# Gating stage of a streaming trunk: u and the mixing laid out as token rows, products turned in blocks and by transfers

## The chip, the cores and the metric

One core of one Trainium2 chip runs the whole program. The metric is the device time of one execution in microseconds (us), as the median of several. Its engines work at the same time and meet at semaphores: PE (TensorE, matrix products), DVE (VectorE), ACT (ScalarE), POOL (GpSimd) and SP (SyncE, which here only issues transfers).

## What is computed

Six sublayers on 384 tokens (256 of a prompt, 8 streams of 16 new ones) of width 1024: FFN, gated linear attention, FFN, FFN, spatial gating, FFN. The change is in the gating sublayer:

```python
z = gelu(x @ w_in + b_in)                  # (384, 1024) @ (1024, 6144)
u, v = split(z, 2)                         # 3072 channels each
v = layer_norm(v, ln_g, ln_b)              # also an output for the sample tokens
mixed = einsum('gts,bnsgc->bntgc', tril(w_s), v) + b_s   # 4 groups of 768 channels, 128 positions
y = (u * mixed) @ w_out                    # (384, 3072) @ (3072, 1024)
```

## The kernel before

Tokens are three tiles of 128 (t = 0, 1 prompt, 2 sample), so every product is written with tokens either on the 128 partitions ("rows") or along the free axis ("columns"). Every fp32 product of a weight is made of three fp32r matmuls: high by high, high by low, low by high. Weights stream through SBUF in chunks of 128x2048 (1 MB): SP loads chunk n into one of two `raw` buffers once chunk n-2 is split, ACT rounds it into `whi` (`round_chunk`, L505, four slots), DVE subtracts to get `wlo` (`split_chunk`, L828), PE uses both. The order of the chunks and of all work on each engine is written out by hand, engine by engine, and each engine takes its instructions strictly in that order.

The gating sublayer has two stages. First v: six column blocks of 512, three token tiles each, as rows (`rows_group`: the token tile is the stationary operand, 512 weight columns move; L1405 to L1407), a bias, gelu, and statistics on DVE. Then the gating stage, which is what changes. Its loop runs over twelve steps of 256 channels. u is made as columns (`cols_tile`: 128 weight columns are stationary, the 384 tokens move; L1456 to L1458). `normalise(i)` on DVE (L1186) and `affine(i)` on POOL (L1328, L1331) finish the LayerNorm of 256 channels of v, and `load_ln` (L1321) fetches gain and shift. `mix` (L1704) multiplies v, as the stationary operand, by the turned 128x128 mixing matrix in plain fp32, which PE runs as two passes. DVE adds the mixing bias from a broadcast tile (L1226) and multiplies by u (L1235); ACT rounds the product (L809), POOL subtracts for the low part (L1361). Because everything is in columns, these tiles are at once the stationary operands of the output product (`down`, L1466 to L1468), which leaves its sums in banks 0 to 5; `tail` runs the last three chunks token tile by token tile. The FFN sublayers keep their products as rows instead: DVE multiplies (L904) and turns each 32x32 block in place (L911), 16 transfers by SP put the blocks where they belong (L425), ACT and DVE make the high and low parts (L648, L1019).

## Time and profile before

| | |
|---|---|
| median of 3 runs | 2086.18 us (2085.77 to 2086.69) |
| the profiled execution's own time | 2086.31 us |
| its span, first to last instruction | 2084.2 us |
| PE / DVE / ACT / POOL busy | 2074.9 / 965.1 / 711.9 / 156.6 us |
| granted TensorE clock | 1.000 |
| gating stage on PE, first u matmul to last of the tail | 1465.5 to 1684.4 us of the span |

The table is read so: the span is what one execution of the program takes between its first and last instruction, 2.1 us less than its measured time; busy times are sums over instructions, and PE's matmuls overlap each other, so that the start-to-start distance of two is shorter than the duration of one. A line number like L1456 is that of the kernel's source; a helper's line stands for all its callers.

### The profile page before, as it was taken

The page shows a single profiled execution, that of the slowest core. Times are in us where ns is not written, and L with a number is a line of the kernel's source. Part 1 is how long each engine was busy: PE and PEld are TensorE (multiplying, and loading weights), DVE is VectorE, ACT ScalarE, POOL GpSimd, SP SyncE. Part 2 cuts the span into 40 slices and gives each one's busy share as a digit, 9 for nine tenths or more (in the row PEclk, how much of TensorE's full clock was granted, in tenths as well). Part 3 has the DMA queues.
Part 4 walks back from the last instruction along what each step waited for, and adds up shares of the span by engine and source line. Part 5 has one row for each costly group of instructions (what it writes and reads, how often), then busy time and mean ns, then how long its engine had stood idle before and what let it go on. Part 6 is the DMA issues. An engine that isn't in the chain of part 4 may idle for free.

```text
span 2084.2 us, 23626 instructions
## 1 busy us (share of the span) xinstructions
PE 2074.9 (100%) x9688; PEld 1738.4 (83%) x9688; DVE 965.1 (46%) x984; ACT 711.9 (34%) x790; POOL 156.6 (8%) x159
## 2 busy tenths in 40 slices
PE   9999999999999999999999999999999999999998
PEld 7888888898788888888888888888999888888887
DVE  6433344636654444436443343465644464433334
ACT  5322322454333322224322233343333343322232
POOL 0000000002200000000000000010544400000000
PEclk9999999999999999999999999999999999999999
DMA  6554444464445444435444444444434335444442
GB/s 206 170 174 136 136 138 156 125 196 147 146 123 191 136 145 151 155 121 162 140 161 140 142 159 153 157 144 153 164 119 134 136 105 168 148 150 161 137 136 86
DMA packets 188608, 307.90 MB, mean 148 GB/s; under 512 B 16419, under 2 KB 88355, under 8 KB 188374
## 3 DMA queue, kind: packets, MB, share of 16 engines
q1 hardware_dynamic: 181926, 291.68, 42.6%
q0 software_dynamic: 4016, 13.67, 2.1%
q8 instruction: 77, 1.26, 0.2%
q10 hardware_dynamic: 2560, 1.05, 0.2%
q14 instruction: 29, 0.24, 0.0%
HBM read 273.31 MB, written 7.86 MB: 135 GB/s over the span
## 4 chain that ended last, share of the span: by engine, by line
PE 98%; DMA 1%; issue 1%; POOL 0%; DVE 0%; ACT 0%; DVEq 0%; POOLq 0%; ACTq 0%
PE bank L1407 19%; PE bank L1406 19%; PE bank L1405 19%; PE bank L1466 10%; PE bank L1467 10%; PE bank L1468 10%; PE bank L1456 2%; PE bank L1458 2%; PE bank L1457 2%; PE bank L1704 1%; PE bank L1390 1%; DMA gla_state_sample<-s_sb 1%; PE bank L1417 0%; PE bank L1555 0%; PE bank L1556 0%
## 5 line engine op out<-in xcount | busy, mean ns | idle before, releaser
L828 DVE TENSOR_TENSOR wlo_sb<-raw_sb,whi_sb 128x2048 fp32r<-128x2048 f32 x243 | 550.6, 2276 | 530.4 <-ACT whi_sb L505 530.3
L1405 PE MATMUL bank<-whi_sb,xhi_sb 128*128 128x512 f32 x1704 | 663.8, 390 | 0.0
L1407 PE MATMUL bank<-whi_sb,xlo_sb 128*128 128x512 f32 x1704 | 663.0, 389 | 0.0
L1406 PE MATMUL bank<-wlo_sb,xhi_sb 128*128 128x512 f32 x1704 | 662.9, 389 | 0.0
L505 ACT ACTIVATE whi_sb<-raw_sb 128x2048 fp32r<-128x2048 f32 x243 | 456.7, 1905 | 542.2 <-PE bank L1407 355.4
L1407 PEld LDWEIGHTS bank<-whi_sb,xlo_sb 128*128 128x128 f32 x1704 | 319.9, 188 | 66.3
L1406 PEld LDWEIGHTS bank<-wlo_sb,xhi_sb 128*128 128x128 f32 x1704 | 319.9, 188 | 66.0
L1405 PEld LDWEIGHTS bank<-whi_sb,xhi_sb 128*128 128x128 f32 x1704 | 319.9, 188 | 66.0
L1466 PE MATMUL bank<-whi_sb,hhi_sb 128*128 128x512 f32 x768 | 299.0, 389 | 0.0
L1468 PE MATMUL bank<-whi_sb,hlo_sb 128*128 128x512 f32 x768 | 298.8, 389 | 0.0
L1467 PE MATMUL bank<-wlo_sb,hhi_sb 128*128 128x512 f32 x768 | 298.8, 389 | 0.0
L1468 PEld LDWEIGHTS bank<-whi_sb,hlo_sb 128*128 128x128 f32 x768 | 144.2, 188 | 29.9
L1466 PEld LDWEIGHTS bank<-whi_sb,hhi_sb 128*128 128x128 f32 x768 | 144.2, 188 | 29.8
L1467 PEld LDWEIGHTS bank<-wlo_sb,hhi_sb 128*128 128x128 f32 x768 | 144.2, 188 | 29.8
L1019 DVE TENSOR_TENSOR hlo_sb<-moved_sb,hhi_sb 128x512 fp32r<-128x512 f32 x96 | 60.9, 686 | 224.8 <-ACT hhi_sb L648 224.8
L904 DVE TENSOR_TENSOR rows_g_sb<-bank,rows_g_sb 128x512 f32<-128x512 f32 x96 | 66.3, 691 | 196.7 <-PE bank L1407 196.7
L637 ACT ACTIVATE rows_g_sb<-bank 128x512 f32<-128x512 f32 x84 | 50.0, 595 | 263.9 <-PE bank L1407 263.5
L648 ACT ACTIVATE hhi_sb<-moved_sb 128x512 fp32r<-128x512 f32 x96 | 54.0, 623 | 238.5 <-DMA moved_sb<-turned_sb 238.3
L1261 POOL TENSOR_TENSOR rstd_y_sb<-mean_y_sb,minus_half_sb 128x1 f32<-128x1 f32 x18 | 9.9, 548 | 1538.4 <-DVE mean_y_sb L840 1538.4
L1456 PE MATMUL bank<-xhi_sb,whi_sb 128*128 128x384 f32 x256 | 86.1, 336 | 0.0
L1458 PE MATMUL bank<-xhi_sb,wlo_sb 128*128 128x384 f32 x256 | 85.7, 335 | 0.0
L1457 PE MATMUL bank<-xlo_sb,whi_sb 128*128 128x384 f32 x256 | 85.6, 334 | 0.0
(167 smaller groups left out, 1423.6 us busy)
## 6 DMA issues: line engine op xcount, KB each, us to landing
raw_sb<-ffn_w_up SPq DMA_DIRECT2D x64, 1024.0 KB, 5.6
raw_sb<-ffn_w_down SPq DMA_DIRECT2D x64, 1024.0 KB, 4.9
raw_sb<-ffn_w_gate SPq DMA_DIRECT2D x62, 1024.0 KB, 5.3
raw_sb<-sgu_w_in SPq DMA_DIRECT2D x24, 1024.0 KB, 5.0
moved_sb<-turned_sb SPq DMA_DIRECT2D x448, 48.0 KB, 2.0
raw_sb<-sgu_w_out SPq DMA_DIRECT2D x12, 1024.0 KB, 4.9
raw_sb<-gla_w_in SPq DMA_DIRECT2D x11, 1024.0 KB, 5.2
raw_sb<-gla_w_out SPq DMA_DIRECT2D x4, 1024.0 KB, 5.6
```

Source lines behind the costliest of these rows:

```text
L505: act.activation(whi[:, n % NSLOT, filled(n)], raw[:, n % NRAW, filled(n)], ACT.Copy).then_inc(w_hi, 1)
L828: dve.tensor_tensor(wlo[:, n % NSLOT, filled(n)], raw[:, n % NRAW, filled(n)], whi[:, n % NSLOT, filled(n)].bitcast(F32), ALU.subtract).th ...
L904: dve.tensor_tensor(rows_g[:, t, :], bank[:, :], rows_g[:, t, :], ALU.mult).then_inc(rows_prod, 1)
L1405: pe.matmul(out, xhi[:, k, tokens(t)], w_hi_part, start=k == 0, stop=False)
L1406: pe.matmul(out, xhi[:, k, tokens(t)], w_lo_part, start=False, stop=False)
L1407: mm = pe.matmul(out, xlo[:, k, tokens(t)], w_hi_part, start=False, stop=k == DK - 1)
L1456: pe.matmul(out, w_hi_part, xhi[:, k, :], start=k == 0, stop=False)
L1457: pe.matmul(out, w_hi_part, xlo[:, k, :], start=False, stop=False)
L1458: mm = pe.matmul(out, w_lo_part, xhi[:, k, :], start=False, stop=k == DK - 1)
L1466: pe.matmul(out, hi[:, tokens(t)], w_hi_part, start=start, stop=False)
L1467: pe.matmul(out, hi[:, tokens(t)], w_lo_part, start=False, stop=False)
L1468: done.append(pe.matmul(out, lo[:, tokens(t)], w_hi_part, start=False, stop=stop))
```

## The change

u is made as rows like v and the FFN products: six blocks c of 512 channels, three tiles t each, in banks 6 and 7. Its bias is no longer a per-partition operand of the gelu but a broadcast row tile `u_rows`, fetched by POOL for each block and added by DVE (`add_u`). The mixing takes the turned matrix as the stationary operand and 512 channels of v as the moving one; a block that spans two groups is two pieces (`mix_pieces`: blocks 1 and 4). Its bias now varies along partitions, so one instruction adds it from PSUM and multiplies by u (`mixed_u`). The product is in rows; DVE turns its 32x32 blocks into the place of v, which is free by then, and 16 transfers per block on SP move them (`move_u`; half of the last block's are ACT's), after which ACT and DVE make the high and low parts (`hi_u`, `lo_u`). POOL no longer subtracts, and stores v of the sample block by block. The order of the weight chunks becomes u(c+1), u(c+1), out(2c-2), out(2c-1). The FFN's semaphores `last_in` are merged into one.

The core of the diff (removed lines are in the kernel above):

```diff
-    def u_chunk(i):
-        return 2 * VB + (i if i < 2 else 2 * (i - 1))
+    def u_chunk(c):
+        return 2 * VB + (4 * c - 2 if c else 0)
     def out_chunk(i):
-        return 2 * VB + (3 + 2 * i if i < UB - 2 else 2 * (UB - 2) + 2 + i - (UB - 2))
+        return u_chunk(i // 2 + 1) + 2 + i % 2 if i < UB - 2 else 2 * VB + 2 * UB - 2 + i - (UB - 2)
+    def mix_pieces(c):
+        size = HALF // SPATIAL
+        ends = [at for at in range(size, HALF, size) if c * BANK < at < (c + 1) * BANK] + [(c + 1) * BANK]
+        return [((c * BANK if i == 0 else ends[i - 1]), end, (end - 1) // size) for i, end in enumerate(ends)]
+    def products_to(c, t):
+        return sum(NT * len(mix_pieces(i)) for i in range(c)) + (t + 1) * len(mix_pieces(c))
...
+        def u_turns(c, q, r, first, last):
+            target = moved_first if c == 0 else v[:, :, half(c - 1)]
+            return (target[32 * q:32 * q + 32, first:last, r * P:(r + 1) * P],
+                    v[32 * r:32 * r + 32, first:last, c * BANK + q * P:c * BANK + (q + 1) * P])
+        def u_moved_rows(c, t):
+            rows = moved_first[:, t, :] if c == 0 else v[:, t, half(c - 1)]
+            return rows.rearrange("p (r k i) -> p k r i", r=4, k=4)
...
+                    def move_u(c, first, last, signal, quarters=range(4)):
+                        sp.wait_ge(u_turned, NT * c + last)
+                        if c > 0:
+                            sp.wait_ge(u_lo, NT * c)
+                        for q in quarters:
+                            for r in range(4):
+                                to, rows = u_turns(c, q, r, first, last)
+                                sp.dma_start(to, rows).then_inc(signal, 16)
+                    load_wide(n0 + u_chunk(0), w_in, 0)
+                    load_wide(n0 + u_chunk(1), w_in, BANK)
+                    load_out(0)
+                    load_out(1)
+                    move_u(0, 0, NT, u_moved)
+                    for c in range(1, VB - 1):
+                        load_wide(n0 + u_chunk(c + 1), w_in, (c + 1) * BANK)
+                        load_out(2 * c)
+                        move_u(c, 0, NT, u_moved)
+                        load_out(2 * c + 1)
+                    load_out(UB - 2)
+                    load_out(UB - 1)
+                    move_u(VB - 1, 0, 1, u_moved, range(2))
+                    move_u(VB - 1, 1, NT, u_last, range(2))
             for t in range(NT):
...
+                    def gelu_u(c, t):
+                        act.wait_ge(u_add, NT * c + t + 1)
+                        act.activation(u_act[:, t, :], u_act[:, t, :], ACT.Gelu).then_inc(u_gelu, 1)
+                    def hi_u(c, first=0, last=NT):
+                        if (c, last) == (VB - 1, NT):
+                            act.wait_ge(u_last, 256)
+                        else:
+                            act.wait_ge(u_moved, 256 * (c + 1))
+                        if c > 0:
+                            act.wait_ge(u_lo, NT * c)
+                        if c >= 2:
+                            act.wait_ge(down_mm, down0[b] + 2 * c - 2)
+                        for t in range(first, last):
+                            act.activation(hhi[:, c % 2 * 4:c % 2 * 4 + 4, tokens(t)].rearrange("p k (r i) -> p k r i", i=32),
+                                           u_moved_rows(c, t), ACT.Copy).then_inc(u_hi, 1)
...
+                    for c in range(VB):
+                        if c > 0:
+                            round_chunk(n0 + out_chunk(2 * c - 2))
+                            round_chunk(n0 + out_chunk(2 * c - 1))
+                        gelu_u(c, 0)
+                        if c > 0:
+                            hi_u(c - 1)
+                        gelu_u(c, 1)
+                        gelu_u(c, 2)
+                        if 0 < c < VB - 1:
+                            round_chunk(n0 + u_chunk(c + 1))
+                            round_chunk(n0 + u_chunk(c + 1) + 1)
+                    round_chunk(n0 + out_chunk(UB - 2))
+                    act.wait_ge(u_lo, NT * (VB - 1))
+                    move_u(0, 1, u_moved)
+                    round_chunk(n0 + out_chunk(UB - 1))
+                    hi_u(VB - 1, 0, 1)
+                    move_u(1, NT, u_last)
+                    hi_u(VB - 1, 1, NT)
...
+                    def add_u(c, t):
+                        dve.wait_ge(u_rows_in, 16 * (c + 1))
+                        dve.wait_ge(ut_mm, NT * c + t + 1)
+                        if c > 0:
+                            dve.wait_ge(u_turned, NT * (c - 1) + t + 1)
+                        dve.tensor_tensor(u_act[:, t, :], banks[6 + t % 2][:, :], u_rows[:, :], ALU.add).then_inc(u_add, 1)
+                    def mixed_u(c, t):
+                        bank = banks[t] if c == 0 else banks[7 - t % 2]
+                        dve.wait_ge(u_gelu, NT * c + t + 1)
+                        dve.wait_ge(mix_mm, NT * c + t + 1)
+                        for begin, end, g in mix_pieces(c):
+                            at = slice(begin - c * BANK, end - c * BANK)
+                            column = t // NP * SPATIAL + g
+                            dve.scalar_tensor_tensor(u_act[:, t, at], bank[:, at], mix_bias[:, column:column + 1], u_act[:, t, at],
+                                                     ALU.add, ALU.mult).then_inc(u_prod, 1)
+                        dve.wait_ge(u_prod, products_to(c, t))
+                        if t == NP:
+                            dve.wait_ge(v_stored, 16 * (c + 1))
+                        dve.transpose(v[:, t, half(c)].rearrange("p (q k i) -> p k q i", q=4, k=4), u_act[:, t, :])\
+                           .then_inc(u_turned, 1)
+                    def lo_u(c, first=0, last=NT):
+                        for t in range(first, last):
+                            dve.wait_ge(u_hi, NT * c + t + 1)
+                            low, high = (buf[:, c % 2 * 4:c % 2 * 4 + 4, tokens(t)].rearrange("p k (r i) -> p k r i", i=32)
+                                         for buf in (hlo, hhi))
+                            dve.tensor_tensor(low, u_moved_rows(c, t), high.bitcast(F32), ALU.subtract).then_inc(u_lo, 1)
+                    for c in range(VB):
+                        add_u(c, 0)
+                        add_u(c, 1)
+                        if c > 0:
+                            lo_u(c - 1)
+                            split_chunk(n0 + out_chunk(2 * c - 2))
+                            split_chunk(n0 + out_chunk(2 * c - 1))
+                        add_u(c, 2)
+                        if c < VB - 1:
+                            normalise(2 * c + 2)
+                            normalise(2 * c + 3)
+                        mixed_u(c, 0)
+                        if c == VB - 1:
+                            split_chunk(n0 + out_chunk(UB - 2))
+                        elif c > 0:
+                            split_chunk(n0 + u_chunk(c + 1))
+                        mixed_u(c, 1)
+                        mixed_u(c, 2)
+                        if c == VB - 1:
+                            lo_u(c, 0, 1)
+                            split_chunk(n0 + out_chunk(UB - 1))
+                            lo_u(c, 1, NT)
+                        elif c > 0:
+                            split_chunk(n0 + u_chunk(c + 1) + 1)
             boundary(LAST)
...
+                    def load_u_rows(c):
+                        pool.dma_start(u_rows[:, :], a["sgu_b_in"][j:j + 1, c * BANK:(c + 1) * BANK].to_broadcast([P, BANK]))\
+                            .then_inc(u_rows_in, 16)
+                    pool.wait_ge(xt_mm, 6 * b + 6)
+                    load_u_rows(0)
+                    for c in range(VB):
+                        affine(2 * c)
+                        affine(2 * c + 1)
+                        pool.wait_ge(ln_done, 2 * c + 2)
+                        if c > 0:
+                            pool.wait_ge(v_stored, 16 * c)
+                        pool.dma_start(outs["sgu_v_sample"][j].rearrange("b l c -> (b l) c")[:, half(c)], v[:, NP, half(c)])\
+                            .then_inc(v_stored, 16)
+                        if c > 0:
+                            pool.wait_ge(u_add, NT * c)
+                            load_u_rows(c)
+                    pool.wait_ge(v_stored, 16 * VB)
             boundary(LAST)
...
+                    def mix(c, t):
+                        pe.wait_ge(ln_done, 2 * c + 2)
+                        bank = banks[t] if c == 0 else banks[7 - t % 2]
+                        if c > 0:
+                            pe.wait_ge(*((u_add, NT * c + t + 2) if t < 2 else (u_prod, products_to(c, 0))))
+                        for begin, end, g in mix_pieces(c):
+                            at = slice(begin - c * BANK, end - c * BANK)
+                            mm = pe.matmul(bank[:, at], w_turned[:, t // NP, g, :], v[:, t, begin:end], start=begin == c * BANK,
+                                           stop=end == (c + 1) * BANK, skip_group_check=True)
+                        mm.then_inc(mix_mm, 1)
+                    for c in range(VB):
+                        for t in range(NT):
+                            if c == 1 and t < 2:
+                                pe.wait_ge(u_add, NT - t)
+                            if c > 1 and t < 2:
+                                pe.wait_ge(u_prod, products_to(c - 1, t + 1))
+                            if t == 2:
+                                pe.wait_ge(u_add, NT * c + 1)
+                            rows_group(b, n0 + u_chunk(c), t, banks[6 + t % 2][:, :], fresh=False).then_inc(ut_mm, 1)
+                        if c == 0:
+                            pe.wait_ge(v_add, NT * VB)
                             for t in range(NT):
...
+                                mix(c, t)
+                            continue
+                        mix(c, 0)
+                        pe.wait_ge(u_lo, NT * c)
+                        down(n0 + out_chunk(2 * c - 2), h_tiles(2 * c - 2), c == 1)
+                        mix(c, 1)
+                        mix(c, 2)
+                        if c < VB - 1:
+                            down(n0 + out_chunk(2 * c - 1), h_tiles(2 * c - 1), False)
                     def before_sgu(t, c):
...
+                        if c == 1:
+                            pe.wait_ge(u_lo, NT * (VB - 1) + t + 1)
...
```

**DVE** at the end of the LayerNorm statistics and the start of the gating stage. `ln_var` is the last of the statistics. Before:

```order
L1209 TENSOR_SCALAR ln_var_sb<-ln_mean_var_sb 128x3 [waits ln_aggr]
L828 TENSOR_TENSOR wlo_sb<-raw_sb,whi_sb 128x2048 [waits w_hi] x2
L1186 TENSOR_SCALAR v_sb<-v_sb,ln_mean_var_sb,ln_rstd_sb 128x256 [waits ln_pow]
L1186 TENSOR_SCALAR v_sb<-v_sb,ln_mean_var_sb,ln_rstd_sb 128x256 x5
L828 TENSOR_TENSOR wlo_sb<-raw_sb,whi_sb 128x2048 [waits w_hi,ws_in]
L1226 TENSOR_TENSOR mixed_sb<-bank,b_spatial_sb 128x256 [waits mix_mm]
L1226 TENSOR_TENSOR mixed_sb<-bank,b_spatial_sb 128x128
L1226 TENSOR_TENSOR mixed_sb<-bank,b_spatial_sb 128x256 [waits mix_mm]
L1226 TENSOR_TENSOR mixed_sb<-bank,b_spatial_sb 128x128
L1235 TENSOR_TENSOR mixed_sb<-mixed_sb,u_act_sb 128x384 [waits mix_out,u_gelu] x2
```

After; `u_act` is the tile of u, `u_rows` its bias:

```order
L1266 TENSOR_SCALAR ln_var_sb<-ln_mean_var_sb 128x3 [waits ln_aggr]
L885 TENSOR_TENSOR wlo_sb<-raw_sb,whi_sb 128x2048 [waits w_hi] x2
L1243 TENSOR_SCALAR v_sb<-v_sb,ln_mean_var_sb,ln_rstd_sb 128x256 [waits ln_pow]
L1243 TENSOR_SCALAR v_sb<-v_sb,ln_mean_var_sb,ln_rstd_sb 128x256 x5
L1278 TENSOR_TENSOR u_act_sb<-bank,u_rows_sb 128x512 [waits ut_mm,u_rows_in] x3
L1243 TENSOR_SCALAR v_sb<-v_sb,ln_mean_var_sb,ln_rstd_sb 128x256 x6
L1287 SCALAR_TENSOR_TENSOR u_act_sb<-bank,mix_bias_sb,u_act_sb 128x512 [waits mix_mm,u_gelu]
L1292 STREAM_TRANSPOSE v_sb<-u_act_sb 128x4x4x32 [waits u_prod]
L1287 SCALAR_TENSOR_TENSOR u_act_sb<-bank,mix_bias_sb,u_act_sb 128x512 [waits mix_mm,u_gelu]
L1292 STREAM_TRANSPOSE v_sb<-u_act_sb 128x4x4x32 [waits u_prod]
L1287 SCALAR_TENSOR_TENSOR u_act_sb<-bank,mix_bias_sb,u_act_sb 128x512 [waits mix_mm,u_gelu]
L1292 STREAM_TRANSPOSE v_sb<-u_act_sb 128x4x4x32 [waits v_stored,u_prod]
```

The first instruction that reads a u matmul's bank is now L1278, behind six normalising instructions; before, ACT read it (its gelu).

**SP's queue** in the middle of the gating stage, two steps before:

```order
L358 DMA raw_sb<-sgu_w_out 128x2x1024 [waits w_lo]
L358 DMA raw_sb<-sgu_w_in 128x8x256 [waits w_lo]
L358 DMA raw_sb<-sgu_w_out 128x2x1024 [waits w_lo]
L358 DMA raw_sb<-sgu_w_in 128x8x256 [waits w_lo]
L358 DMA raw_sb<-sgu_w_out 128x2x1024 [waits w_lo]
```

and one block after, where `v_sb<-v_sb` are the transfers that move turned blocks:

```order
L377 DMA raw_sb<-sgu_w_in 128x4x512 [waits w_lo] x2
L377 DMA raw_sb<-sgu_w_out 128x2x1024 [waits w_lo]
L513 DMA v_sb<-v_sb 32x3x128 [waits u_lo,u_turned]
L513 DMA v_sb<-v_sb 32x3x128 x15
L377 DMA raw_sb<-sgu_w_out 128x2x1024 [waits w_lo]
L377 DMA raw_sb<-sgu_w_in 128x4x512 [waits w_lo] x2
```

Sixteen small transfers now stand between the loads of out(2c) and out(2c+1).

**POOL** from the statistics' end, before:

```order
L1328 TENSOR_TENSOR v_sb<-v_sb,ln_rows_sb 128x3x256 [waits ln_norm,ln_in1]
L1331 TENSOR_TENSOR v_sb<-v_sb,ln_rows_sb 128x3x256 [waits ln_gain]
L1321 DMA ln_rows_sb<-sgu_ln_g 128x256 [waits ln_done]
L1321 DMA ln_rows_sb<-sgu_ln_b 128x256
L1361 TENSOR_TENSOR ulo_sb<-mixed_sb,uhi_sb 128x384 [waits u_hi] x2
L1328 TENSOR_TENSOR v_sb<-v_sb,ln_rows_sb 128x3x256 [waits ln_norm,ln_in0]
```

and after, where `u_rows_sb<-sgu_b_in` fetches the bias of block 1 (the first block's is fetched ahead of all this):

```order
L1440 DMA sgu_v_sample<-v_sb 128x512 [waits ln_done]
L1401 TENSOR_TENSOR v_sb<-v_sb,ln_rows_sb 128x3x256 [waits ln_norm,ln_in0]
L1404 TENSOR_TENSOR v_sb<-v_sb,ln_rows_sb 128x3x256 [waits ln_gain]
L1394 DMA ln_rows_sb<-sgu_ln_g 128x256 [waits ln_done]
L1394 DMA ln_rows_sb<-sgu_ln_b 128x256
L1401 TENSOR_TENSOR v_sb<-v_sb,ln_rows_sb 128x3x256 [waits ln_norm,ln_in1]
L1404 TENSOR_TENSOR v_sb<-v_sb,ln_rows_sb 128x3x256 [waits ln_gain]
L1394 DMA ln_rows_sb<-sgu_ln_g 128x256 [waits ln_done]
L1394 DMA ln_rows_sb<-sgu_ln_b 128x256
L1440 DMA sgu_v_sample<-v_sb 128x512 [waits v_stored,ln_done]
L1429 DMA u_rows_sb<-sgu_b_in 128x512 [waits u_add]
L1401 TENSOR_TENSOR v_sb<-v_sb,ln_rows_sb 128x3x256 [waits ln_norm,ln_in0]
```

The subtractions are gone from POOL's order, and a bias load stands behind each pair of affines.

## Rows read from the trace of the kernel before

**Rows 1.** The page: busy time by engine, and the chain that ended last.

```profile
PE 2074.9 (100%) x9688; PEld 1738.4 (83%) x9688; DVE 965.1 (46%) x984; ACT 711.9 (34%) x790; POOL 156.6 (8%) x159
...
PE 98%; DMA 1%; issue 1%; POOL 0%; DVE 0%; ACT 0%; DVEq 0%; POOLq 0%; ACTq 0%
```

**Rows 2.** One gating period in a window: us, then busy (and count) by engine, clock, DMA.

```profile
1521.00:1539.00 18.00, 18.00 (x97) 16.38 (x97) 7.64 (x11) 5.74 (x7) 8.65 (x6) 1.00 0.41 131
```

**Rows 3.** PE in order of time, gating stage: start us, us, engine, line, operation.

```profile
1465.54 0.33 PE L1456 MATMUL bank<-xhi_sb,whi_sb 128*128 128x384 f32 x1
...
1478.05 0.33 PE L1456 MATMUL bank<-xhi_sb,whi_sb 128*128 128x384 f32 x1
...
1482.21 1.77 PE L1704 MATMUL bank<-w_turned_sb,v_sb 128*128 128x128 f32 x12
1483.75 0.44 PE L1456 MATMUL bank<-xhi_sb,whi_sb 128*128 128x384 f32 x1
...
1494.49 0.40 PE L1466 MATMUL bank<-whi_sb,uhi_sb 128*128 128x512 f32 x1
...
1499.94 0.39 PE L1466 MATMUL bank<-whi_sb,uhi_sb 128*128 128x512 f32 x1
```

**Rows 4.** Groups by form, PE: busy us and mean ns of one, pipelining included.

```profile
L1466 PE MATMUL bank<-whi_sb,hhi_sb 128*128 128x512 f32 x768 | 299.0, 389 | 0.0
...
L1704 PE MATMUL bank<-w_turned_sb,v_sb 128*128 128x128 f32 x144 | 21.1, 283 | 0.1
...
L1417 PE MATMUL bank<-raw_sb,x_cols_sb 128*128 128x512 f32 x16 | 7.3, 599 | 0.1
```

**Rows 5.** DVE in order of time: normalising, beside POOL and without it.

```profile
1475.22 5.17 DVE L1186 TENSOR_SCALAR v_sb<-v_sb,ln_mean_var_sb,ln_rstd_sb 128x256 f32<-128x256 f32 x6
...
1506.40 1.05 DVE L1186 TENSOR_SCALAR v_sb<-v_sb,ln_mean_var_sb,ln_rstd_sb 128x256 f32<-128x256 f32 x3
```

**Rows 6.** POOL in order of time, the same stretch.

```profile
1476.41 1.89 POOL L1328 TENSOR_TENSOR v_sb<-v_sb,ln_rows_sb 128x768 f32<-128x768 f32 x1 [2.57 <-DVE v_sb L1186]
1478.38 1.86 POOL L1331 TENSOR_TENSOR v_sb<-v_sb,ln_rows_sb 128x768 f32<-128x768 f32 x1
1480.53 0.62 POOL L1321 DMA_DIRECT2D ln_rows_sb<-sgu_ln_g  x1 [0.30 <-POOL v_sb L1331]
1481.16 0.55 POOL L1321 DMA_DIRECT2D ln_rows_sb<-sgu_ln_b  x1
```

**Rows 7.** DVE in order of time, an FFN block: product, transpose, low parts.

```profile
1075.89 0.69 DVE L904 TENSOR_TENSOR rows_g_sb<-bank,rows_g_sb 128x512 f32<-128x512 f32 x1 [0.71 <-PE bank L1407]
...
1077.25 2.25 DVE L828 TENSOR_TENSOR wlo_sb<-raw_sb,whi_sb 128x2048 fp32r<-128x2048 f32 x1
...
1100.68 1.90 DVE L1019 TENSOR_TENSOR hlo_sb<-moved_sb,hhi_sb 128x512 fp32r<-128x512 f32 x3 [7.40 <-ACT hhi_sb L648]
```

**Rows 8.** SP's queue in order of time, the same FFN block.

```profile
1088.23 10.23 SPq L425 DMA_DIRECT2D moved_sb<-turned_sb  x16
1098.51 1.14 SPq L358 DMA_DIRECT2D raw_sb<-ffn_w_up  x2
```

**Rows 9.** ACT in order of time, the same FFN block.

```profile
1100.01 1.68 ACT L648 ACTIVATE hhi_sb<-moved_sb 128x512 fp32r<-128x512 f32 x3 [9.45 <-DMA moved_sb<-turned_sb]
1103.84 1.92 ACT L505 ACTIVATE whi_sb<-raw_sb 128x2048 fp32r<-128x2048 f32 x1 [2.15 <-DMA raw_sb<-ffn_w_up]
```

**Rows 10.** DMA issues: operation and count, KB each, median us to landing.

```profile
raw_sb<-ffn_w_gate SPq DMA_DIRECT2D x62, 1024.0 KB, 5.3
...
raw_sb<-sgu_w_out SPq DMA_DIRECT2D x12, 1024.0 KB, 4.9
...
ln_rows_sb<-sgu_b_in POOLq DMA_DIRECT2D x6, 256.0 KB, 4.4
```

**Rows 11.** DVE at the stage's end: the next FFN's first split, then its normalised tokens.

```profile
1665.03 2.29 DVE L828 TENSOR_TENSOR wlo_sb<-raw_sb,whi_sb 128x2048 fp32r<-128x2048 f32 x1 [0.80 <-ACT whi_sb L505]
...
1672.26 1.42 DVE L870 SCALAR_TENSOR_TENSOR z_sb<-x_sb,rstd_x_sb,g_pre_sb 128x512 f32<-128x512 f32 x2 [0.72 <-POOL rstd_x_sb L1261]
```

More of the change, by code:

```diff
@@ L202, in build_trunk @@
         moved_in = [sem(f"moved_in{q}") for q in range(4)]
-        last_in = [sem(f"last_in{q}") for q in range(4)]
+        last_in = sem("last_in")
         h_hi = sem("h_hi")
@@ L416, in _, with move @@
                         load_small()
-                    def move(c, first, last, signal, quarters=range(4)):
+                    def move(c, first, last, signals, quarters=range(4)):
                         at = ALL * ffn_no[b] + NT * c
@@ L446, in _ @@
                             load_down(2 * c + 1)
-                            move(c, 1, NT, last_in, range(2))
+                            move(c, 1, NT, [last_in] * 4, range(2))
                 if kind == "gla":
@@ L639, in hi_h @@
                     def hi_h(c, first=0, last=NT):
-                        for q in range(4):
-                            if (c, last) == (FC - 1, NT):
-                                act.wait_ge(last_in[q], 64 * (f + 1))
-                            else:
+                        if (c, last) == (FC - 1, NT):
+                            act.wait_ge(last_in, 256 * (f + 1))
+                        else:
+                            for q in range(4):
                                 act.wait_ge(moved_in[q], 64 * (FC * f + c + 1))
@@ L811, in _, with move_u @@
+                    def move_u(first, last, signal):
+                        act.wait_ge(u_turned, NT * (VB - 1) + last)
+                        for q in range(2, 4):
+                            for r in range(4):
+                                to, rows = u_turns(VB - 1, q, r, first, last)
+                                act.dma_start(to, rows).then_inc(signal, 16)
                     for n in range(2, 4):
                         round_chunk(n0 + 2 * VB + n)
-                    for i in range(UB):
-                        gelu_u(i)
-                        if i < UB - 1:
-                            round_chunk(n0 + u_chunk(i) + NSLOT)
-                        if i > 0:
-                            hi_u(i - 1)
-                        if 2 <= i < UB - 1:
-                            round_chunk(n0 + out_chunk(i - 2) + NSLOT)
@@ L1496, in tail, with h_tiles @@
                             turn_x(b + 1, 0)
+            def h_tiles(i):
+                return [(hhi[:, (2 * i + k2) % 8, :], hlo[:, (2 * i + k2) % 8, :]) for k2 in range(2)]
             pe.wait_ge(warm_set, 2)
@@ L1693, in _ @@
                     pe.wait_ge(ws_done, 2)
-                    def mix(i):
-                        pe.wait_ge(ln_done, i + 1)
-                        for j in range(2):
-                            c = 2 * i + j
-                            g = c * SPATIAL // (HALF // P)
-                            pe.wait_ge(u_gelu, min(c + 3, 2 * UB))
-                            if i == UB - 1:
-                                pe.wait_ge(mix_out, 2 * c - 2)
-                            for t in range(NT):
-                                mm = pe.matmul(banks[6 + j][:, tokens(t)], v[:, t, c * P:(c + 1) * P],
-                                               w_turned[:, t // NP, g, :], start=True, stop=True)
-                            mm.then_inc(mix_mm, 1)
```

145 lines of the change are left out of this document (28 added, 117 removed).

## The prediction, made before the changed kernel ran

> **What bounds the kernel now.** The page is read first: PE is busy for the whole span, and the chain of waits that ended last lies on PE for 98% [rows 1]. So a microsecond counts only where PE's own stream gets shorter or has to wait. Then one period of the gating stage in the table of windows: 18.00 us of 18 with PE busy, at a granted clock of 1.00, with DVE at 7.64, ACT at 5.74 and POOL at 8.65 us [rows 2]. The other engines have slack in sum; what matters below is their order. Third, PE in order of time gives the price of a matmul as the distance between starts: 24 matmuls of 384 columns from 1478.05 to 1482.21 are 173.3 ns each, 24 of 512 from 1494.49 to 1499.94 are 227.1 ns [rows 3], against 160 and 213.3 ns at one column per cycle of 2.4 GHz. So each costs about 13.5 ns beside its columns.
>
> **PE's own stream.** u: 24 tiles of 24 matmuls were 576 x 173.3 ns = 99.8 us; 18 groups of 24 are 432 x 227.1 = 98.1 us. Gain 1.7 us.
>
> The Trainium skill (TensorE: Matmul & The Clock Gate, section "Back-to-back issue gap") gives columns over 2.4 plus 2.5 ns for a warm matmul alone; with that, 144 matmuls fewer would save an estimated 0.36 us. The trace disagrees by its 13.5 ns, so the sum goes by the trace.
>
> Mixing: twelve steps of 12 fp32 passes, each 1482.21 to 1483.75, 1.54 us [rows 3], are 18.5 us; a short wait for the gelu's bank is in it. A wide fp32 pass of this operand size is not in the stage, but one of 512 columns lasts 599 ns in the first FFN's first group [rows 4]. A 512-column fp32r matmul lasts 389 ns there at a distance of 227, so 162 ns of a duration overlap; that makes 437 ns a pass. 6 blocks x 3 tiles x 2 passes are 36 x 437 = 15.7 us, and the two split blocks add 12 starts, 0.1 us. Gain 2.7 us. The output product is unchanged. Together **-4.4 us**, if nothing waits. Its bounds are -3 (fp32 passes at 480 ns) and -5.
>
> **Block 0: the third tile.** PE fills banks 6 and 7 with tiles 0 and 1 and needs bank 6 again for tile 2. Before, ACT's gelu emptied it at once. Now `add_u(0,0)` does, and on DVE it stands behind both `normalise` calls. These ran from 1475.22 and took 5.17 us, to 1480.39 [rows 5]; nothing ahead of them changes. The first u matmul started at 1465.54 [rows 3], so tile 2 is wanted at 1465.54 + 48 x 0.227 = 1476.4. It starts after 1480.3 + 0.7 (an add of this size took 0.69 [rows 7]) = 1481.0. **+4.6 us**; between 1.5 (the six unhindered, see next) and 5.
>
> Why six took 5.17: three alone took 1.05 [rows 5]. POOL's affine started at 1476.41 and 1478.38 [rows 6], and the fifth and sixth ended with it. DVE and POOL hold each other up. I take 5.17 for every six beside an affine, 2.0 as the other bound. I take it too that a split, which also runs SBUF to SBUF, is held, that adds and products out of PSUM are not, and that the transpose, SBUF to SBUF, is not (the other case is a rival below).
>
> The Trainium skill (GPSIMD Engine Reference, section "Key points") names whom POOL contends with: VectorE instructions in a two-port mode or with two SBUF inputs. The trace agrees for the normalising. By the rule a transpose, with its one input, would be free; no row here shows one beside POOL.
>
> **Block 1: the bias row.** `load_u_rows(1)` stands on POOL behind affine(2) and (3). Tile 2 ends at 1486.4, its add at 1487.2, three normalisings at 1488.3. An affine is 1.85 + 1.85, its loads with their gap 1.5 [rows 6], twice, and the store 0.6: issue at 1488.3 + 10.4 + 0.6 = 1499.3. Such a load lands 4.4 us later [rows 10], the add takes 0.7: 1504.4. PE, after mixing (2.7 us) at 1489.2 and two tiles, wants bank 6 at 1500.1. **+4.3 us** (0 to 6).
>
> **Block 1: the first output product.** `down(0)` needs block 0's products moved, rounded and split. DVE: 1487.2 + 5.2 normalising, then three pairs of product and transpose of 1.36 each (1075.89 to 1077.25 [rows 7]): 1496.5. SP's 16 transfers start at 1088.23 and ACT's first high part at 1100.01 [rows 8, 9]: 11.8 us. The third low part ends 2.6 us after that (1102.58 [rows 7]), `split_chunk(out 0)` 2.3 later: 1513.2. PE is there at 1504.4 + 5.45 + 0.9 = 1510.8. **+2.4 us**.
>
> **Blocks 2 to 5: a cycle that is longer than PE's work.** D is the start of a block's first `down`. PE from D to the next: 36 matmuls of output product twice (16.4), mixing 2.65, three u tiles 16.35: 35.4 us. The others, from D: split of out(2c-1) 2.2; add 0.7; six normalisings 5.2 beside POOL, to D+8.1; first pair, to D+9.5; split of u(c+1), held by POOL's second affine (D+9.2 to 11.05), to D+13.3; two pairs, to D+16.1. SP then issues 16 transfers, 10.28 us until the next load goes out (1088.23 to 1098.51 [rows 8]): D+26.4. That load is out(2c+1); it lands 4.9 later [rows 10] and **ACT stands waiting for it** ahead of everything else: its rounding (1.9 [rows 9]), `gelu_u` 0.6, `hi_u`. First high part after 0.67, three low parts 1.9, split of out(2c) 2.3 [rows 7, 9, 11]: D+38.6. 3.2 us of PE idle in each of four blocks, **+12.8 us**. With normalisings at 2.0 and the split not held it would be D+34: no wait. With transposes held as well, 1.5 more each.
>
> **The end.** In block 5, nothing is normalised; ACT rounds out 10 (load wanted at D, rounded D+6.9), issues 8 transfers at some 0.64 us, rounds out 11, makes the high part: low part at D+15.2. PE, after one `down`, two mixings and 2.7 us of tail, wants it at D+12.8. **+2.4 us**. The next FFN's first chunk is queued on SP behind these transfers: SP's last eight go from D+11.9 to D+17.1, landing 5.3 [rows 10], rounding 1.9, split 2.3: D+26.6. From that split's end to the first normalised tokens it was 5.7 us (1667.32 to 1673.0 [rows 11]); PE wants to turn them at D+30.2 and has them at D+32.3. **+2.1 us** (0 to 4).
>
> **At nothing.** ACT's gelu without a bias operand, the fewer bias instructions, the loss of POOL's subtractions: off PE's path, cover as in [rows 2]. The same bytes of weights move. The merged `last_in` changes no wait's time.
>
> **Sum.** 4.6 + 4.3 + 2.4 + 12.8 + 2.4 + 2.1 = 28.6 of waiting, less 4.4: +24.2 us on the profiled execution's own 2086.31 (span 2084.2 and 2.1 around it; the median of the runs is 2086.18, 0.1 less). I predict **2110 us**.
>
> **Rivals.**
> *The cycle is covered* (0.15). DVE is not held in blocks 2 to 5, so that D+34 holds and PE never waits there. For it: POOL loses its 12 pairs of subtractions. Against: [rows 5] show the hold with no subtraction running. The first-block and end waits stay, 15.8 - 4.4 = +11.4: 2097.7.
> *Transposes are held too* (0.13). Three more holds of up to 1.85 in block 0 and one or two per block: 4 x 1.5 + 3.5, +9.5 on the forecast: 2120. For it: they are SBUF to SBUF, as the normalising. Against: it streams one operand, in whole 32x32 blocks.
> *No wait decides: faster* (0.05). Its place is the third tile of block 0, its point DVE's arrival at `add_u(0,0)` before 1475.7. Only if that and the cycle come out covered does PE keep its 4.4 us: 2081.9. Against it: 1480.39 in [rows 5] with the same instructions ahead.
> *The change does nothing* (0.02): gains and waits cancel, 2086; this takes a total wait of 4.4, as much as the first alone.
> The forecast, 2103 to 2117 by itself, has 0.65.
>
> **Range and chances.** From the covered cycle to held transposes with a little beside each: 2096 to 2124. A measurement of this kernel tells about 0.2%, 4.2 us, from no change. Faster 0.05, same 0.02, slower 0.93.
>
> **What would show it.** In the changed kernel's trace: PE idle before the third u tile of block 0 near 1476, released by DVE's L1278; before the third tile of block 1, by DVE's bias add whose wait ends with the landing of `u_rows`; 2 to 4 us before the first matmul of the first `down` in each of blocks 1 to 5, released by DVE's split or `lo_u`; ACT idle before the rounding of an out chunk, until its DMA. The distance of the D's near 38.6 us. Mixing passes near 437 ns apart. It would be wrong if SP's 16 transfers took much less than 10 us there, or the chunk behind them landed sooner.

## The result, and the profile after

The changed kernel takes 2115.73 us (median of 4 runs, 2114.58 to 2117.36) against 2086.09 (4 runs, 2085.77 to 2086.69): a ratio of 1.0142, with a 95% interval of 1.013 to 1.0154. The forecast was 2110, range 2096 to 2124: right in its sign, and within its range, 5.7 us low. The profiled execution took 2114.58 us, 28.3 more than that of before; 28.0 of them arise between the first u matmul and the next FFN's first one (1465.30 to 1712.09 us, against 1465.54 to 1684.35 before). What follows accounts for the profiled execution; the median lies 1.2 us above it, and no trace shows why.

The page of the changed kernel: busy time by engine, then the chain that ended last.

```profile
PE 2078.5 (98%) x9448; PEld 1716.0 (81%) x9448; DVE 1002.6 (47%) x989; ACT 707.9 (34%) x778; POOL 128.3 (6%) x146
...
PE 92%; DVE 3%; issue 2%; DMA 1%; SPq 1%; POOL 1%; ACT 0%; DVEq 0%; POOLq 0%; ACTq 0%
```

Against [rows 1], PE's share of the chain has fallen from 98% to 92%, and DVE (3%), SP's queue (1%) and POOL (1%) are on it. PE in order of time shows where: the rows before and behind the idle stretches (the bracket is the idle time and what ended it).

```profile
1475.96 0.39 PE L1483 MATMUL bank<-whi_sb,xlo_sb 128*128 128x512 f32 x1
1480.70 0.50 PE L1481 MATMUL bank<-whi_sb,xhi_sb 128*128 128x512 f32 x1 [4.36 <-DVE u_act_sb L1278]
...
1506.93 0.80 PE L1481 MATMUL bank<-whi_sb,xhi_sb 128*128 128x512 f32 x1 [5.38 <-DVE u_act_sb L1278]
...
1553.38 0.47 PE L1542 MATMUL bank<-whi_sb,hhi_sb 128*128 128x512 f32 x1 [2.04 <-DVE wlo_sb L885]
...
1593.25 0.47 PE L1542 MATMUL bank<-whi_sb,hhi_sb 128*128 128x512 f32 x1 [4.35 <-DVE wlo_sb L885]
...
1683.68 0.50 PE L1542 MATMUL bank<-whi_sb,hhi_sb 128*128 128x512 f32 x1 [0.96 <-DVE hlo_sb L1300]
...
1702.50 0.33 PE L1466 MATMUL bank<-consts_sb,z_sb 128*128 128x128 f32 x1 [3.52 <-DVE z_sb L927]
```

The row 1475.96 is the 48th u matmul, the next starts 4.74 us later instead of 0.23. Counted so, as the distance of starts less one matmul's own, PE waits eight times: 4.5 (block 0's third tile), 5.55 (block 1's), 2.2, 4.5, 1.75 and 2.4 (the first output product of blocks 2 to 5), 1.1 and 3.7 (the end): 25.75 us.

That is less than the 28.0 that have to be explained, and the matmuls got cheaper besides. The table of windows shows the rest: us, busy time and count by engine, granted clock, DMA share and GB/s, for the wait of block 0 and the matmuls behind it, the matmuls behind block 1's wait, and the wait of block 2 with what follows it.

```profile
1475.96:1480.70 4.74, 0.39 (x2) 0.00 (x1) 4.74 (x6) 0.02 (x1) 4.13 (x3) 1.00 0.96 328
1481.50:1484.90 3.40, 3.40 (x9) 2.62 (x8) 0.00 (x0) 0.41 (x1) 3.32 (x2) 0.50 0.37 75
...
1506.93:1512.20 5.27, 5.27 (x12) 4.17 (x13) 2.28 (x4) 2.80 (x5) 0.00 (x0) 0.50 0.16 37
1550.74:1553.38 2.64, 0.60 (x3) 0.04 (x1) 2.64 (x3) 0.00 (x0) 0.00 (x0) 1.00 0.00 0
1553.38:1556.00 2.62, 2.62 (x12) 2.17 (x13) 2.62 (x3) 0.00 (x0) 0.00 (x0) 1.00 0.56 159
```

From 1481.50 the granted clock is 0.50: TensorE's lower level, 1.2 GHz of 2.4, and 8 matmuls start 0.427 us apart instead of 0.227. It is so for 12 matmuls behind the 5.5 us, for some 8 behind the wait of 4.5 us before 1593.25, and for 6 from 1703.78, but not behind the 2.2 us before 1553.38. Together that is about 7 us. 25.75 + 7 - 28.0 leaves 4.8 us that PE's own stream got shorter; e13 below gives it without this subtraction. Mixing is now six passes of 512 columns per unsplit block, 0.428 to 0.433 us apart.

The cycle of blocks 2 to 5, with PE's first output product at D = 1593.25. First DVE in order of time:

```profile
1595.83 5.16 DVE L1243 TENSOR_SCALAR v_sb<-v_sb,ln_mean_var_sb,ln_rstd_sb 128x256 f32<-128x256 f32 x6
1600.91 0.74 DVE L1287 SCALAR_TENSOR_TENSOR u_act_sb<-bank,mix_bias_sb,u_act_sb 128x512 f32<-128x512 f32 x1
1601.68 0.71 DVE L1292 STREAM_TRANSPOSE v_sb<-u_act_sb 128x512 f32<-128x512 f32 x1
1602.32 3.94 DVE L885 TENSOR_TENSOR wlo_sb<-raw_sb,whi_sb 128x2048 fp32r<-128x2048 f32 x1
...
1608.33 0.71 DVE L1292 STREAM_TRANSPOSE v_sb<-u_act_sb 128x512 f32<-128x512 f32 x1
```

ACT, its rounding of out(2c+1), with the idle time ahead of it:

```profile
1624.80 1.92 ACT L545 ACTIVATE whi_sb<-raw_sb 128x2048 fp32r<-128x2048 f32 x1 [11.33 <-DMA raw_sb<-sgu_w_out]
```

SP's queue: the 16 transfers, and the load of out(2c+1) behind them:

```profile
1609.07 10.67 SPq L513 DMA_DIRECT2D v_sb<-v_sb  x16
1619.79 0.60 SPq L377 DMA_DIRECT2D raw_sb<-sgu_w_out  x1
```

The third transpose ends at D+15.8 (forecast 16.1), the load behind SP's transfers goes out at D+26.5 (26.4), ACT rounds it at D+31.5 after 11.33 us of waiting (31.3), and PE's next D is 1632.03, D+38.8. The four distances from one D to the next are 37.73, 39.87, 38.78 and 37.80; the forecast had 38.6.

### The profile page after: what moved, and what is told of

Same layout as the page of the kernel before. It is cut to its first block, busy times and chain, and to the rows that moved or that the text cites. A ratio compares the mean times of both kernels' runs of the same rounds, so it can differ in the third digit from the quotient of the medians.

```text
span 2112.7 us, 23193 instructions
## 1 busy us (share of the span) xinstructions
PE 2078.5 (98%) x9448; PEld 1716.0 (81%) x9448; DVE 1002.6 (47%) x989; ACT 707.9 (34%) x778; POOL 128.3 (6%) x146
## 4 chain that ended last, share of the span: by engine, by line
PE 92%; DVE 3%; issue 2%; DMA 1%; SPq 1%; POOL 1%; ACT 0%; DVEq 0%; POOLq 0%; ACTq 0%
PE bank L1481 19%; PE bank L1483 19%; PE bank L1482 19%; PE bank L1542 9%; PE bank L1544 9%; PE bank L1543 9%; SPq L513 1%; PE bank L1466 1%; DVE v_sb L1243 1%; DVE wlo_sb L885 1%; DMA raw_sb<-sgu_w_out 1%; PE bank L1532 1%; PE bank L1533 1%; PE bank L1534 1%; PE bank L1631 0%
## 5 line engine op out<-in xcount | busy, mean ns | idle before, releaser
L1481 PE MATMUL bank<-whi_sb,xhi_sb 128*128 128x512 f32 x1848 | 722.2, 391 | 9.7 <-DVE u_act_sb L1278 9.7
L1482 PE MATMUL bank<-wlo_sb,xhi_sb 128*128 128x512 f32 x1848 | 720.6, 390 | 0.0
L1483 PE MATMUL bank<-whi_sb,xlo_sb 128*128 128x512 f32 x1848 | 720.5, 390 | 0.0
L1481 PEld LDWEIGHTS bank<-whi_sb,xhi_sb 128*128 128x128 f32 x1848 | 347.9, 188 | 82.9 <-DVE u_act_sb L1278 10.6
L1482 PEld LDWEIGHTS bank<-wlo_sb,xhi_sb 128*128 128x128 f32 x1848 | 347.9, 188 | 72.3 <-issue 0.2
L1483 PEld LDWEIGHTS bank<-whi_sb,xlo_sb 128*128 128x128 f32 x1848 | 347.9, 188 | 72.3
L1542 PE MATMUL bank<-whi_sb,hhi_sb 128*128 128x512 f32 x912 | 358.7, 393 | 11.2 <-DVE wlo_sb L885 10.2
L1543 PE MATMUL bank<-wlo_sb,hhi_sb 128*128 128x512 f32 x912 | 356.1, 390 | 0.0
L1544 PE MATMUL bank<-whi_sb,hlo_sb 128*128 128x512 f32 x912 | 356.1, 390 | 0.0
L1543 PEld LDWEIGHTS bank<-wlo_sb,hhi_sb 128*128 128x128 f32 x912 | 172.0, 189 | 36.2 <-issue 0.7
L968 DVE STREAM_TRANSPOSE turned_sb<-rows_g_sb 128x512 f32<-128x512 f32 x96 | 68.3, 712 | 3.3
L1278 DVE TENSOR_TENSOR u_act_sb<-bank,u_rows_sb 128x512 f32<-128x512 f32 x18 | 12.2, 687 | 61.0 <-issue 27.4
```

The lines of the kernel that those rows point to most:

```text
L968: dve.transpose(turned[:, t, :].rearrange("p (q k i) -> p k q i", q=4, k=4), rows_g[:, t, :])\
L1481: pe.matmul(out, xhi[:, k, tokens(t)], w_hi_part, start=k == 0, stop=False)
L1482: pe.matmul(out, xhi[:, k, tokens(t)], w_lo_part, start=False, stop=False)
L1483: mm = pe.matmul(out, xlo[:, k, tokens(t)], w_hi_part, start=False, stop=k == DK - 1)
L1542: pe.matmul(out, hi[:, tokens(t)], w_hi_part, start=start, stop=False)
L1543: pe.matmul(out, hi[:, tokens(t)], w_lo_part, start=False, stop=False)
```

## The experiments

All are edits of the changed kernel. The theory is the prediction's: links of one chain, with clock falls on top. The rivals are that one link is all of it, or that each wait stands by itself.

**Block 0's adds, and the bias rows.**

```
e1: add_u(0, 0); wait ln_pow; normalise(0); add_u(0, 1); normalise(1)
e2: POOL, block c > 0: load_u_rows(c) ahead of affine(2 * c)
```

> The changed kernel, with DVE's bias adds of block 0 taken out from behind the normalising: the first ahead of it, the second between its halves. Theory (the waits are a chain): PE no longer stands 4.5 us before the third u tile, and its eight matmuls of 0.427 us there go at 0.227. But mixing then waits for POOL's second affine, which ended at 1485.06 and comes 0.7 later: mixing starts near 1485.7 instead of 1487.9. The bias row of block 1 follows the third tile and lands some 4 us earlier, so the wait of 5.4 us in block 1 shrinks to about 3. Sum: 4 to 5 us less than the changed kernel, 2111. Rival (each wait stands by itself): 6 us less, 2109. Rival (only the cycle of blocks 2 to 5 sets the end): no change, 2115.

> The changed kernel, with the load of a block's bias row put ahead of POOL's two affines instead of behind them. Theory (the wait of 5.4 us in block 1 covers another): the third tile of block 1 starts at once, but the first output product still needs block 0's products: their last split ended near 1514.6, so PE stands there for some 6.5 us instead, and the output product starts near 1514.8 instead of 1515.65. About 1 us less than the changed kernel, 2114 to 2115. Rival (the wait is the bias row's alone): 5.4 us of idling and 2.6 us of half clock less, 2107.

Measured: e1 2116.55 us, no gain at all where 2111 was expected; e2 2115.29, as expected. DVE in order of time shows it idle ahead of its first add in e1:

```profile
1479.26 0.69 DVE L1274 TENSOR_TENSOR u_act_sb<-bank,u_rows_sb 128x512 f32<-128x512 f32 x1 [4.40 <-DMA u_rows_sb<-sgu_b_in]
```

Block 0's wait has a second cover: the bias row itself, which POOL issues behind its power (the layer norm's 1/sqrt), at 1473.4, and which lands at 1479.3. The theory of e1 was wrong there: PE still waited 4.0 us for the third tile, then 2.1 us before mixing, for POOL's affine, which now came later, and 5.2 us in block 1. In e2 it held: the wait in block 1 went, and the same time came back ahead of the first output product, which now started at 1514.21 (PE in order of time):

```profile
1514.21 0.76 PE L1542 MATMUL bank<-whi_sb,hhi_sb 128*128 128x512 f32 x1 [6.83 <-DVE wlo_sb L885]
```

**SP's queue, the hold (of DVE by POOL's affine), the load behind the queue.**

```
e3: SP issues q = 0, 1 of move_u in blocks 0 to 4; ACT q = 2, 3
e4: affine(i): rows[:, :, 0:8] instead of all 256 columns
e9: DVE splits u's second chunk before mixed_u(c, 2);
    SP: load_out(2c + 1) before move_u(c), all 16 on SP
```

> The changed kernel, with 8 of the 16 transfers of blocks 0 to 4 issued by ACT beside SP's 8, as the last block has it. Theory (a cycle through SP's queue): the load behind SP's transfers goes out 5.1 us earlier in each block, the cycle falls from 38.6 to 33.5 us, below PE's 35.4, and the four distances between the first output products, 37.73, 39.87, 38.78 and 37.80, become 35.4 to 35.8 each: 11 to 12 us less, 2104. Rival (the hold of DVE by POOL sets the cycle): the waits stay, 2115. Rival (the transfers' bytes, not their issue, take the time): 2115 too, with landings that are no earlier.

> The changed kernel, with POOL's affines cut to 8 columns of 256: most of v gets neither the gain nor the bias of the layer norm. Theory (DVE is held up by POOL, and that is what carries the cycle over PE's time): six normalisings take 2.1 us instead of 5.2 and the split 2.2 instead of 3.8; the wait for block 0's third tile falls from 4.5 to about 1.5, the bias row comes early, and the cycle falls to 34 us, under PE's 35.4, with SP's 16 transfers in place. A wait of some 4 us before the first output product stays (SP's transfers of block 0), and those of the end. 2093. Rival (the queue alone carries it, the hold is hidden): only the waits of blocks 0 and 1 shrink, 2104.

> The changed kernel, with the load of the second output chunk put ahead of SP's 16 transfers in blocks 1 to 4, and for that the split of the second u chunk ahead of the third pair of product and transpose; all 16 transfers stay on SP. Theory (what carries the cycle over PE's time is that a load stands behind the transfers, 10.7 + 4.9 us, where the products themselves need 10.7 + 2): the first low part comes near D+32, the split behind it ends at D+35.7 against PE's 35.4; waits of 0.3 to 0.6 us in each block, 10 to 11 us less than the changed kernel, 2105. Rival (the transfers as such are too slow): waits of 2 us or more stay in each block, 2112.

Measured: e3 2102.88 us (ratio to the kernel before 1.008, 1.0065 to 1.0095), D to D 35.3 us (1550.58 to 1585.89), and no wait over 0.5 us before any D. e9 2106.43, with waits of 1.7 and 1.4 us in two blocks where 0.3 to 0.6 in each was expected. e4 2101.52: nearer the rival's 2104 than the theory's 2093, but the cycle did get shorter, which the rival denies. The mean distance falls from 38.55 us to 35.3 (e3), 36.2 (e4) and 36.1 (e9), and PE's own time in it is 35.3: each edit removes most of the idling, so none of the three links is the cause by itself. In e4 the six normalisings took 2.02 us, but the split behind the first pair then waited for another thing, the landing of its chunk and ACT's rounding (DVE in order of time):

```profile
1590.59 2.29 DVE L885 TENSOR_TENSOR wlo_sb<-raw_sb,whi_sb 128x2048 fp32r<-128x2048 f32 x1 [0.86 <-ACT whi_sb L545]
```

and SP's 16 transfers took 11.72 us in this block instead of 10.67 (10.2 in the two blocks before it). The third transpose ended at D+12.3 (D = 1583.73), 3.5 us earlier than with the hold, and this distance came to 36.35 us, not 34. Block 0 kept 4.1 us for the bias row where 1.5 was expected. The longer cycle, this row, and the half clock behind the waits that stayed are what 2093 left out.

**The granted clock.**

```
e8, PE before tile 2 of blocks 0 and 1:
    for _ in range((24, 30)[c]):
        pe.matmul(banks[3][:, 0:TOK], xhi[:, 0, 0:P], xhi[:, 0, :], start=True, stop=True)
```

> The changed kernel, with 24 matmuls of 384 columns (4.2 us) put before the third u tile of block 0 and 30 (5.2 us) before that of block 1, on inputs that lie ready and into a bank that is overwritten later: PE is busy in most of the two waits. Theory (the granted clock at half after these waits is owed to TensorE's idling): the tiles behind them go at 0.227 us a matmul from the first, 1.7 us earlier in block 0 and 2.6 us in block 1, of which about 1.5 us come back as a wait before the first output product. 2.5 to 3 us less than the changed kernel, 2113. Rival (the half clock has another cause, the transfers or the other engines at that place): the 0.427 us stay, and the time stays at 2115 or grows by what the added matmuls overrun the wait.

Measured: 2113.01 us. Windows of this kernel, the filled wait and the tile behind it, then the unfilled wait of block 2 and what follows:

```profile
1475.60:1479.76 4.16, 4.16 (x25) 4.12 (x24) 4.16 (x5) 0.00 (x0) 3.70 (x2) 1.00 0.93 308
1480.34:1484.00 3.66, 3.66 (x16) 3.07 (x17) 0.55 (x1) 1.21 (x2) 3.56 (x4) 1.00 0.47 138
...
1547.66:1552.49 4.83, 0.59 (x2) 0.03 (x1) 4.24 (x5) 2.12 (x5) 0.00 (x0) 0.77 0.00 0
1552.49:1556.90 4.41, 4.41 (x11) 3.44 (x11) 4.41 (x7) 0.63 (x1) 0.63 (x1) 0.50 0.77 253
```

With PE busy in the wait the clock stays at 1.00 and 16 matmuls fit in 3.66 us; DVE, POOL and the transfers are about as busy as in the changed kernel's wait. So the half clock is owed to TensorE's own idling. The first output product came 2.9 us earlier (1512.72 against 1515.65), behind a wait of 1.2 us, as expected. Further on, the wait of 2.2 us in block 2 became 4.4, with its own stretch of half clock, and that of 4.5 in block 3 became 1.8, with none.

**All links together.**

```
e5: e1, and load_u_rows(0) ahead of load_ln(0)
e6: e5 + e2 + e3, and load_ln(2c + 2), load_ln(2c + 3) behind affine(2c + 1)
```

> The kernel with DVE's bias adds of block 0 taken out from behind the normalising, and block 0's bias row loaded before POOL's loads of the layer norm's gain instead of behind its power. Theory (the first wait had two covers, the order on DVE and the row's landing at 1479.3, and behind both stands the affine): no idling before the third u tile of block 0; PE then stands some 4 us before mixing, until POOL's second affine ends near 1485.8; the row of block 1 comes 2.5 us earlier and PE stands 5 us there. About 2 us less than the changed kernel, 2113. Rival (row and add are all of it): 6 us less, 2109.5.

> The kernel with five edits of order at once: block 0's adds out from behind the normalising, its bias row early, the later bias rows ahead of the affines, the loads of the layer norm's rows behind both affines of a block, and half of SP's 16 transfers on ACT. Theory (the waits are a chain and all five links are needed): left are some 3 us before mixing in block 0, under 1 us before the first output product, nothing in blocks 2 to 5, 4 to 5 us before the turning of x at the end, and two stretches of half clock of 1.5 us each behind them; less 4.4 us of matmuls: 2086.1 - 4.4 + 3 + 0.7 + 4.5 + 3 = 2093. Rival (PE did not get shorter, the gain in the sum is nothing): 2097.

Measured: e5 2112.94, e6 2093.88 us, both as expected. In e5 the third tile starts at once, and PE waits 4.2 us before mixing instead. Behind such a wait the fp32 passes run at half clock too: a window of e6, 5 passes in 4.40 us (most 0.853 us apart):

```profile
1484.80:1489.20 4.40, 4.40 (x5) 1.82 (x6) 3.30 (x8) 0.00 (x0) 3.44 (x7) 0.50 0.55 131
```

**Is there a version that beats both?**

```
e11: e6; SP loads the next FFN's first chunk before its last 8 transfers,
     ACT rounds it before hi_u(5, 1, 3); DVE splits out(2c - 2) before lo_u(c - 1)
e10: e11, and PE does mix(0, t) behind the first u tile of block 1
e12: e11, and DVE splits u chunk 1's second half behind normalise(1)
e13: e12, that split behind add_u(0, 2); block 0's products ahead of
     normalise(2); POOL stores v's rows ahead of its loads
```

> The five edits of before and three more of order: block 0's mixing behind the first u tile of block 1 on PE, so that PE has a tile to compute while POOL's affine ends; the split of a first output chunk ahead of the low parts on DVE; the load of the next FFN's first chunk ahead of the last 8 transfers on SP, its rounding ahead of the last high parts on ACT. Theory: from 2093.9 us of the five edits, 3.2 us of waiting before mixing and 3.3 us of half clock behind it go, 1.3 us before u's first tile of block 1 (it needs the bank of block 0's third) and 1 to 2 before the first output product come; the wait at the end falls from 4.4 to about 1.7 us and its 1.3 us of half clock go: 2086, with 2083 to 2089 about it: what the change saves on PE, 4.4 us, is just about spent on the waits that stay. Rival (the saving on PE is not real): 2090. Rival (the first output product waits longer, as the mixing is later): 2090 as well, with its idling there.

> As the kernel beside it, but with block 0's mixing left in its place, behind block 0's third tile. Theory: the wait of 3.2 us before mixing and its passes at 0.853 us stay, the end is as short as there: 2093.9 - 2.7 - 1.3 = 2090, 4 us over the other. Rival (what is waited before mixing would be waited before the first output product anyway): the same as the other kernel, within 1 us.

> The kernel of eight edits with mixing in its place, and one more: on DVE the split of the second u chunk of block 1 (2.2 us) goes behind block 0's normalising instead of ahead of it. Theory: the first normalising starts near 1473.7 instead of 1475.7, POOL's second affine ends 2 us earlier, PE's wait of 3.4 us before mixing falls to 1.5 us; after waits of 2.9 us and less no half clock was seen in most cases, so the 1.7 to 2 us of slow mixing passes go too: 2088.3 - 3.9 = 2084.4, under the kernel of before. Rival (POOL's affine does not follow, since its gain rows land late or the power does): 2088.

> As the kernel with the normalising first, but the split of the second u chunk of block 1 stands behind block 0's third bias add, where POOL has no affine left, then block 0's three pairs of product and transpose, and only then the normalising for block 1; POOL stores v's rows ahead of its loads. Theory (DVE's split and POOL's affine hold each other: the last add of 1.84 us took 3.73 us beside the split): POOL's affine ends near 1482.5 instead of 1484.4, PE's wait before mixing falls from 3.1 to about 1.3 us and the mixing passes take 0.428 us: 2087.2 - 1.8 - 2.1 = 2083.3, or 0.13% under the kernel of before. Rival (the wait is then before the first output product, whose chain is as late): 2086 to 2087.

Measured: e10 2089.61, e11 2088.26, e12 2087.24 and e13 2084.34 us. In e10 the rival held: PE waited 3.6 us before the first output product, since mixing, and with it the chain of product, transpose, transfer and rounding, came later. So e11, forecast 4 us behind e10, came out 1.4 us ahead of it; its rival, the same within 1 us, was nearer. e12 missed its 2084.4: POOL's first affine started some 2 us earlier (1474.65 against 1476.88 in e11), but the second lost it beside the moved split. POOL in order of time:

```profile
1480.66 3.73 POOL L1416 TENSOR_TENSOR v_sb<-v_sb,ln_rows_sb 128x768 f32<-128x768 f32 x1
```

In e13, with that split elsewhere, POOL in order of time has the same operation at its usual length,

```profile
1481.20 1.81 POOL L1421 TENSOR_TENSOR v_sb<-v_sb,ln_rows_sb 128x768 f32<-128x768 f32 x1
```

and the window of block 0's mixing has all of it at full clock, behind a wait of 1.2 us:

```profile
1483.20:1485.40 2.20, 2.20 (x6) 1.00 (x7) 2.20 (x2) 0.39 (x1) 2.08 (x4) 1.00 0.34 119
```

Its ratio to the kernel before is 0.9992, 0.9983 to 1.0001: the wide forms with some ten edits of order are no slower, and a gain is not certain.

e13 also checks PE's own stream. No granted clock below 1.00 falls in its gating stage, and from the first u matmul to the next FFN's first it takes 216.95 us against 218.81, with 3.2 us of waiting left in it (1.2 before mixing, 0.8 and 1.2 at the end). So the stream itself is 1.9 + 3.2 = 5.1 us shorter.

## Why the prediction was right, step by step

The path and most of its links were right, and the total fell into the range. One term was left out, the granted clock, and two errors of the other sign hid part of it. Forecast and measured, term by term:

**Block 0's third tile** (+4.6; 4.5 measured). The size was right, the cause incomplete: the step took the add's place on DVE for the only condition. `add_u` also waits for its bias row, and in e1 and e4, where DVE is ready sooner, the tile starts only 0.7 and 0.4 us earlier. Behind both lies POOL's affine, which mixing waits for (e5). So DVE's early arrival at the add, which the rival "no wait decides" names as its point at this place, would not have saved the 4.6 us.

**Block 1's bias row** (+4.3; 5.5). The order on POOL was as traced out. The mis-sized term is the landing, 5.2 us instead of 4.4 (issued 1500.96, add at 1506.18); POOL's issue came 1.7 us later than forecast, and PE 1.3, since the third tile of block 0 had run in part at half clock.

**Block 1's first output product** (+2.4; nothing). DVE has block 1's first adds ahead of these low parts, and PE stood in the row's wait meanwhile; the longer wait there, with its slow matmuls, covered this one. e2 shows it: 7.0 us before that product when the row is early. The two are one wait of 5.5 to 7 us, not a sum.

**The cycle** (+12.8; 10.9 of waiting). The mean distance was 38.55 us against 38.6. The difference in waiting is mostly half clock, 1.6 us in the third distance, which filled time that PE would else have waited. Any one of three edits removes most of it (e3, e4, e9), as a cycle only slightly too long suggests.

**The end** (+2.4 and +2.1; 1.1 and 3.7): 4.5 and 4.8 in sum. Early loading and rounding of the next FFN's chunk took the second from 4.6 us in e6 to 1.2 (e11).

**PE's own stream** (-4.4; -4.8 by subtraction, -5.1 in e13). The wide fp32 pass, put at 437 ns from the duration of another group's 512-column pass, was 428 to 433.

**Left out: the granted clock.** The forecast read 1.00 in [rows 2] and kept it for a stream that would stand still eight times. About 7 us of PE's time went there. 28.6 of waiting became 25.75; so 24.2 - 2.85 - 0.4 + 7 = 28.0. The forecast missed by 3.8 us and the term is 7, so its nearness owes something to errors that cancel. Not all of that is chance: where other engines set the pace, slow matmuls only fill PE's waiting. The four cycles took 154.2 us against 154.4 forecast with 1.6 of half clock in them; time was lost before them (first output product at 1515.65, forecast 1513.2) and at the end. For the same reason the 7 us are no forecast of what a full clock would give: e8 took some 4 us away in blocks 0 and 1 and was 2.7 us faster. The Trainium skill (TensorE: Matmul & The Clock Gate, section "HAM oscillation — how this bites in real kernels") describes a kernel that falls to the lower clock again and again while it waits for data; the rows of the changed kernel and of e8 agree (0.50 behind waits, 1.00 where the wait is filled), and it should have been weighed as a term of the sum.

**The rivals.** "Transposes are held too" fell: 18 of them took 12.8 us, 0.712 each, with POOL's affine running beside several. "The cycle is covered" fell, since DVE was held as in [rows 5] (5.16 for six, 3.94 for a split). The Trainium skill (GPSIMD Engine Reference, section "Key points") names VectorE's instructions in a two-port mode or with two SBUF inputs as those that contend: the split has two SBUF inputs and the transpose one. The trace agrees: the split takes 3.94 us beside the affine and 2.29 in e4, the transpose 0.71 in all 18. In which mode the transpose and the normalising run, no row shows.

## What to carry to other kernels

When a wait is taken away, ask what else the same instruction and the next one on that engine wait for: here the add, its bias row and POOL's affine stood one behind the other, and taking the first two away gave 0 to 2.8 us. On a kernel whose TensorE never stands still, price a new wait with the slow matmuls behind it as well: here waits of 3.7 to 5.5 us had 1.5 to 2.6 us of it behind them, which count where PE sets the pace. And a wider operand form saves little where the instruction count was not the limit: some 5 us here, against 33 us of waits and half clock that its staging brought, of which an order made for it left 3 (e13).

## What the runs showed of the hardware that was not expected

- After TensorE stood still for 3.7 to 5.5 us, the changed kernel's rows show granted clock 0.50 for 6 to 12 matmuls, after 2.2 us none; with matmuls in the wait it stayed at 1.00 (e8). fp32 passes go from 0.428 to 0.853 us (e6). The length of a wait did not settle it alone: behind 2.80 us idle the clock was 0.50 (e5, at 1667.18), behind 2.96 us it was 1.00 (e8, at 1630.34).
- The hold between DVE and POOL works both ways: a split of 2.3 us takes 3.94 beside the affine, and the affine's add of 1.81 us takes 3.73 beside a split (e13 against e12).
- 16 transfers from SP's queue took 10.3 to 10.7 us in blocks 0 to 4 of the changed kernel, 10.2 to 11.7 in e4 and up to 12.4 in e9; in e3, 8 on SP and 8 on ACT took 5.5 and 5.9 us side by side in block 3.
